# Attention value products of both key-value heads together at the end of a tile, with one 512-wide split and a second buffer of transposed probabilities

## Chip, cores and metric

One NeuronCore of one Trainium2 chip runs the kernel. The metric is the time of one execution in microseconds (us), as the device measures it; lower is better. A core has five engines that run their own instruction streams and wait for each other through semaphores: TensorE (PE in the profile; PEld are its weight loads), VectorE (DVE), ScalarE (ACT), GpSimd (POOL) and SyncE (SP, which here only issues DMAs).

## What is computed

A hybrid encoder layer on two sequences (1024 and 2048 positions, 1024 channels): RMS norm, a combined input projection, a Fourier mixer on half of the channels beside banded attention on the other half, an output projection with residual, then a second norm, a router and 16 experts, and a last norm. The part that matters here is the attention and what consumes it:

```python
s = einsum('bnqkgd,bnjkd->bnkgqj', qb, kb) * HEAD_DIM**-0.5 + bias     # 8 query heads, 2 kv heads, 3 key blocks
m = maximum(max(s), sink);  p = exp(s - m);  denom = sum(p) + exp(sink - m)
o = einsum('bnkgqj,bnjkd->bnqkgd', (p / denom), vb)
x = x + concat(fourier, o) @ w_out
h = rmsnorm(x, norm_ffn);  logits = h @ w_router
```

Matrix products of activations by weights are kept exact to about fp32 by splitting each operand into a high and a low part and making three products (`three_pass`, lines 115 to 119).

## The kernel before

The kernel is a chain of scopes: `mixer_in`, `fourier`, `attend_and_mix`, `routing`, `experts`. The change lies in `attend_and_mix` (from line 777), which works through 24 tiles of 128 query positions, numbered b = 0 to 23; the 2048-position sequence comes first (b 0 to 15), the other after it (b 16 to 23). The first and the last tile of a sequence (b 0, 15, 16, 23) see two key blocks, all others three (`tiles_of`).

Each tile is done in two halves, kv = 0 and kv = 1, one for each key-value head with its four query heads; below they are called the first and the second half of a tile. Each engine has its own loop over b and kv, in which the order of the calls is written out by hand; nothing reorders it. The loop is a software pipeline: in the half (b, kv) the scores of the *next* half are made, the probabilities of this half are transposed, and the rows of tile b-1, b-2 and b-3 are at later stages. PE's order in a half (lines 1204 to 1228) is:

1. `scores` of the next half, heads 0 to 2 (lines 1135 and 1136);
2. `mix` of tile b-1, output columns c = kv, weight blocks k = 0 to 2 (three products each, lines 117 to 119);
3. `scores` of the next half, head 3. It waits until DVE has read head 0 of the same half out of its bank, as there are three score banks (`S`, line 813);
4. `turn_probs` (line 1159): transposes of this half's probabilities, key blocks 0 and 1; `mix` k = 3 to 5; key block 2; `mix` k = 6 and 7. Block k = 4 (`FG`) is the first that reads attention results, and waits for their split;
5. for b of 3 and more, `partial` of tile b-3 in the first half, `route` of tile b-3 in the second (lines 1191 and 1200): the router's product;
6. `values` (line 1170): the attention value products of this half, from the transposed probabilities `pt_sb` and the tile's values into 256 columns of PSUM bank `VB`. Each key block has two matmuls, one for each pair of heads, on 64 output rows each; in fp32 each is two instructions in the trace, so three key blocks make 12;
7. `turn_rows` of tile b-2 (line 1180): four transposes of a half of that tile's normed rows `h2_sb`. It waits for `h2_done`, which DVE sets at the end of `norm_rows` (line 1092).

DVE's order in a half (lines 1103 to 1123): `o_lo`, the low part of the attention result of the half before (line 1063); `add_max` of the next half, four heads (line 1038), each after its scores; `statistics`; then, in the first half only, `variance` of tile b-2 (line 1081), `f_lo` of tile b (line 1068) and `norm_rows` of tile b-2, which waits for GpSimd's inverse root (line 911), makes four Newton steps (lines 98 to 101) and writes the normed rows (line 1092); then `add_x` (line 1076) and `normalise` of the next half (lines 1054 to 1057).

ACT's order in a half (lines 999 to 1026): `o_hi`, the high part of the attention result of the half before (line 980); `rows_out`; in the first half `squares` of tile b-2; `split_hi` of tile b+1; in the first half `f_hi`; `probs_out` (line 956), which copies the transposed probabilities from PSUM into the one buffer `pt_sb`; `exps` of the next half around them; `partial_out` or `logits_out`. GpSimd makes low parts of queries and keys (`split_lo`, lines 902 and 905) and the inverse roots. SP issues the loads and stores of each tile (lines 877 to 887).

`w_out.raw` (line 667) is the staging buffer of the output weights: its last block is split by ACT and DVE in the first half of tile 0 (lines 1026 and 1123), and after that the buffer is not used.

Of the kernel before, what the change touches and what calls it, by code (L numbers as in the profile page):

```python
# [22 lines left out]
F32 = mybir.dt.float32  # L23
# [753 lines left out]
def attend_and_mix(nc, inputs, mixT, f_keep, x2_rows, gain, g_ffn, w_router, x2, h2, logits):  # L777
# [4 lines left out]
    with ctx:  # L782
# [6 lines left out]
        k_hi, k_lo = (sb(n, [2 * DH, NKV, BAND], F32R) for n in ("k_hi", "k_lo"))  # L789
        probs = sb("probs", [P, NKV, GH, BAND])  # L790
        mx, nm, es, esum, rs, den, gate = (sb(n, [P, NKV, GH]) for n in ("mx", "nm", "es", "esum", "rs", "den", "gate"))
        pt_sb = sb("pt", [P, 3, GH * P])
        m_hi, m_lo = sb("m_hi", [P, 2, KT, P], F32R), sb("m_lo", [P, 2, KT, P], F32R)
        x2_sb, h2_sb = x2_rows, sb("h2", [P, 2, D])
        junk = sb("junk", [P, D], BF16)
# [28 lines left out]

        def rows(kv):
            return slice(kv * DH, (kv + 1) * DH)

        def tiles_for(kv):
            return slice(FG + 2 * kv, FG + 2 * kv + 2)

        def wait(eng, sem_, value):
            if value > 0:
# [99 lines left out]
        @block.scalar  # L932
        def _(act):
            def split_hi(b, kv):
                act.wait_ge(qk_in[b % 2], 64 * (b // 2 + 1))
                wait(act, s_mm, ((b - 1) * NKV + kv + 1) * GH)
                act.activation(q_split[:, heads(kv)], q_raw[:, b % 2, heads(kv)], ACT.Copy).then_inc(qk_hi_done, 1)
                act.activation(k_hi[:, kv, keys(b)], k_raw[:, b % 2, kv, keys(b)], ACT.Copy).then_inc(qk_hi_done, 1)

            def exps(b, kv, chosen):  # L940
                u = b * NKV + kv
                act.wait_ge(stat, u * 2 + 1)
                for h in chosen:
                    act.activation(probs[:, kv, h, keys(b)], probs[:, kv, h, keys(b)], ACT.Exp, bias=nm[:, kv, h:h + 1],
                                   accum_out=rs[:, kv, h:h + 1]).then_inc(exp_done, 1)

            def sink_exp(b, kv):
                act.wait_ge(stat, (b * NKV + kv) * 2 + 2)
                act.activation(esum[:, kv], es[:, kv], ACT.Exp).then_inc(exp_done, 1)

            def probs_out(b, kv, i):
                n = turns["probs", b, kv, i]
                act.wait_ge(turn_mm, n + 1)
                if i == 0:
                    wait(act, pv_mm, b * NKV + kv)
                act.activation(pt_sb[:, i], turn_bank(n), ACT.Copy).then_inc(turn_out, 1)

            def rows_out(t, half):
                n = turns["rows", t, half]
                act.wait_ge(turn_mm, n + 1)  # L960
                if t:
                    act.wait_ge(turn_mm, turns["partial", t - 1] + 1)
                act.activation(h2T[:, half * 4:(half + 1) * 4].rearrange("p k n -> p (k n)"), turn_bank(n), ACT.Copy).then_inc(turn_out, 1)

            def partial_out(t):
                n = turns["partial", t]
                act.wait_ge(turn_mm, n + 1)
                if t:
                    act.wait_ge(turn_mm, turns["logits", t - 1] + 1)
                act.activation(part[:, :], turn_bank(n)[:, :P], ACT.Copy).then_inc(turn_out, 1)  # L970

            def logits_out(t):
                n = turns["logits", t]
                act.wait_ge(turn_mm, n + 1)
                act.activation(lg[:, order[t]], turn_bank(n)[:, :NE], ACT.Copy).then_inc(turn_out, 1)

            def o_hi(b, kv):
                act.wait_ge(pv_mm, b * NKV + kv + 1)
                wait(act, mm, 2 * (b - 1))
                act.activation(m_hi[:, b % 2, tiles_for(kv)].rearrange("p k n -> p (k n)"), ps[:, VB, :2 * P], ACT.Copy).then_inc(o_hi_done, 1)  # L980

            def f_hi(t):
                act.wait_ge(f_in[t % 2], 16 * (t // 2 + 1))
                wait(act, mm, 2 * (t - 1))
                act.activation(m_hi[:, t % 2, :FG], f_raw[:, t % 2], ACT.Copy).then_inc(f_hi_done, 1)

            def squares(t):
                act.wait_ge(x2_done, 2 * t + 2)
                wait(act, sq, t)
                act.activation(junk[:, :], x2_sb[:, t % 2], ACT.Square, accum_out=ssq[:, t % 2:t % 2 + 1]).then_inc(sq, 1)  # L990

            split_hi(0, 0)
            split_hi(0, 1)
            f_hi(0)
            exps(0, 0, range(GH))
            sink_exp(0, 0)
            for i in range(w_out.EARLY, KT - 1):
                w_out.split_hi(act, i)
            for b in range(TT + 3):
                for kv in range(NKV):  # L1000
                    ahead = divmod(b * NKV + kv + 1, NKV)
                    behind = divmod(b * NKV + kv - 1, NKV)
                    if 0 <= behind[0] < TT:
                        o_hi(*behind)
                    if behind[0] >= 2 and behind[0] - 2 < TT:
                        rows_out(behind[0] - 2, behind[1])
                    if kv == 0 and 0 <= b - 2 < TT:
                        squares(b - 2)
                    if b < TT - 1:
                        split_hi(b + 1, kv)  # L1010
                    if kv == 0 and 0 < b < TT:
                        f_hi(b)
                    if b < TT:
                        probs_out(b, kv, 0)
                        probs_out(b, kv, 1)
                    if ahead[0] < TT:
                        exps(*ahead, range(2))
                    if b < TT and tiles_of[b] == 3:
                        probs_out(b, kv, 2)
                    if 0 <= b - 3 < TT:  # L1020
                        (partial_out, logits_out)[kv](b - 3)
                    if ahead[0] < TT:
                        exps(*ahead, range(2, GH))
                        sink_exp(*ahead)
                    if b == 0 and kv == 0:
                        w_out.split_hi(act, KT - 1)

        @block.vector
        def _(dve):
# [27 lines left out]
                    dve.tensor_scalar(probs[:, kv, h, keys(b)], probs[:, kv, h, keys(b)], den[:, kv, h:h + 1], None,  # L1057
                                      ALU.mult).then_inc(normed, 1)

            def o_lo(b, kv):  # L1060
                dve.wait_ge(o_hi_done, b * NKV + kv + 1)
                half = m_hi[:, b % 2, tiles_for(kv)].rearrange("p k n -> p (k n)")
                dve.tensor_tensor(m_lo[:, b % 2, tiles_for(kv)].rearrange("p k n -> p (k n)"), ps[:, VB, :2 * P], half.bitcast(F32),
                                  ALU.subtract).then_inc(o_lo_done, 1)

            def f_lo(t):
# [36 lines left out]
            for b in range(TT + 3):  # L1103
                for kv in range(NKV):
                    ahead = divmod(b * NKV + kv + 1, NKV)
                    behind = divmod(b * NKV + kv - 1, NKV)
                    if 0 <= behind[0] < TT:
                        o_lo(*behind)
                    if ahead[0] < TT:
                        add_max(*ahead)  # L1110
                        statistics(*ahead)
                    if kv == 0 and 0 <= b - 2 < TT:
                        variance(b - 2)
                    if kv == 0 and 0 < b < TT:
                        f_lo(b)
                    if kv == 0 and 0 <= b - 2 < TT:
                        norm_rows(b - 2)
                    if 0 <= b - 1 < TT:
                        add_x(b - 1, kv)
                    if ahead[0] < TT:  # L1120
                        normalise(*ahead)
                    if b == 0 and kv == 0:
                        w_out.split_lo(dve, KT - 1)

        @block.tensor
        def _(pe):
# [11 lines left out]
            def mix(t, c, ks):  # L1138
                for k in ks:
# [1 line left out]
                        wait(pe, x2_done, 2 * (t - 1) + c + 1)  # L1141
                        pe.wait_ge(f_lo_done, t + 1)
                    if k == FG:
                        pe.wait_ge(o_lo_done, (t + 1) * NKV)
                    if t == 0 and c == 0:
                        pe.wait_ge(w_out.lo_done, k + 1)
                    cols = slice(c * 512, (c + 1) * 512)
# [12 lines left out]
                last.then_inc(turn_mm, 1)  # L1160

            def values(b, kv):
                u = b * NKV + kv
                if kv == 0:
                    pe.wait_ge(v_in[b % 2], 16 * (b // 2 + 1))
                wait(pe, o_lo_done, u)
                for i in range(tiles_of[b]):
                    pe.wait_ge(turn_out, turns["probs", b, kv, i] + 1)
                    for half in range(2):
                        last = pe.matmul(ps[rows(half), VB, :2 * P], v_sb[:, b % 2, i, rows(kv)], pt_sb[:, i, half * 2 * P:(half + 1) * 2 * P],  # L1170
                                         start=i == 0, stop=i == tiles_of[b] - 1)
                last.then_inc(pv_mm, 1)

# [30 lines left out]
            for b in range(TT + 3):  # L1204
                for kv in range(NKV):
# [16 lines left out]
                        mix(b - 1, kv, range(6, KT))  # L1222
                    if 0 <= b - 3 < TT:
                        (partial, route)[kv](b - 3)
                    if b < TT:
                        values(b, kv)
                    if 0 <= b - 2 < TT:
                        turn_rows(b - 2, kv)

# [862 lines left out]
```

## Time and profile before

| | us |
|---|---|
| three runs: lowest, median, highest | 2916.84, 2921.19, 2921.61 |
| profiled execution, its own time | 2922.34 |
| its span, first to last instruction | 2920.7 |
| mean granted TensorE clock (1 is 2.4 GHz, 0.5 is 1.2 GHz) | 0.971 |
| PE busy in the span | 2749.4 (94%) |
| DVE, ACT, POOL busy in the span | 1469.6, 1188.2, 369.0 |
| `attend_and_mix` in the span, about | 552 to 1097 |

A row of the timeline view gives the start from the span's start, the duration, engine, line, operation and tiles, and in square brackets the idle time of that engine before it and what ended it. Rows of equal instructions that follow each other are merged with their count; the duration then runs from the first start to the last end. Matmuls overlap: the next starts before the last has ended.

### The profile page before, as it was taken

What the parts mean: (1) busy time and instruction counts of PE and PEld (TensorE: products, weight loads), DVE (VectorE), ACT (ScalarE), POOL (GpSimd) and SP (SyncE); (2) the same over time, 40 slices, a digit from 0 to 9 for tenths busy, and PEclk for the clock granted to TensorE, in tenths of its full rate; (3) what the DMA queues carried; (4) which work ended last, traced back from release to release, by engine and by line L of the source; (5) the groups of instructions that cost most, each with busy time, mean ns of one, the idle gap of its engine ahead of it and who ended that gap; (6) DMA issues with size and microseconds to landing.
All of it is one profiled execution on the core that took longest, in us unless ns stands there. A gap on an engine that the chain in (4) does not pass through costs nothing.

```text
span 2920.7 us, 42282 instructions
## 1 busy us (share of the span) xinstructions
PE 2749.4 (94%) x15505; PEld 2449.5 (84%) x15505; DVE 1469.6 (50%) x2855; ACT 1188.2 (41%) x2076; POOL 369.0 (13%) x300
## 2 busy tenths in 40 slices
PE   7999998799999991699999999999999999999996
PEld 6888877678888870699999999999999999999995
DVE  4343324466676747545444444544444454454358
ACT  4222215656666640243343343334334334433333
POOL 0000000222222210110111110111011111101100
PEclk9999999899999995899999999999999999999998
DMA  5223337644545422344554454554454445445545
GB/s 169 84 90 110 115 120 229 223 130 131 142 137 142 138 81 96 122 142 141 161 158 147 151 145 147 168 158 136 142 179 138 147 147 161 154 145 158 149 175 223
DMA packets 244260, 425.91 MB, mean 146 GB/s; under 512 B 12187, under 2 KB 92996, under 8 KB 243668
## 3 DMA queue, kind: packets, MB, share of 16 engines
q1 hardware_dynamic: 219140, 354.55, 37.0%
q0 software_dynamic: 25040, 70.33, 9.8%
q8 instruction: 45, 0.74, 0.1%
q14 instruction: 35, 0.29, 0.0%
HBM read 334.97 MB, written 91.96 MB: 146 GB/s over the span
## 4 chain that ended last, share of the span: by engine, by line
PE 57%; DVE 2%; issue 0%; DMA 0%; POOL 0%; ACT 0%; DVEq 0%; POOLq 0%; ACTq 0%
PE p_psum L117 18%; PE p_psum L119 18%; PE p_psum L118 18%; PE p_psum L1911 2%; PE p_psum L1898 1%; DVE we_raw L1841 1%; DVE we_raw L1827 0%; DMA p_xe<-h,p_idx_next 0%; DVE p_onehot L1738 0%; DVE p_xe L1827 0%; PE p_psum L2002 0%; PE p_psum L2001 0%; DVE p_hot L1805 0%; POOL p_xe L1617 0%; DVE p_xe L1841 0%
## 5 line engine op out<-in xcount | busy, mean ns | idle before, releaser
L1286 DVE TENSOR_TENSOR we_lo<-we_raw,we_hi 128x1024 fp32r<-128x1024 f32 x384 | 466.9, 1224 | 596.8 <-ACT we_hi L1281 596.2
L117 PE MATMUL p_psum<-p_xT_hi,we_hi 128*128 128x384 f32 x2048 | 693.0, 338 | 0.0
L119 PE MATMUL p_psum<-p_xT_hi,we_lo 128*128 128x384 f32 x2048 | 685.3, 335 | 0.0
L118 PE MATMUL p_psum<-p_xT_lo,we_hi 128*128 128x384 f32 x2048 | 685.0, 334 | 0.0
L1281 ACT ACTIVATE we_hi<-we_raw 128x1024 fp32r<-128x1024 f32 x384 | 400.9, 1056 | 5.8 <-DMA we_raw<-w_gate 5.6
L118 PEld LDWEIGHTS p_psum<-p_xT_lo,we_hi 128*128 128x128 f32 x2048 | 384.7, 188 | 0.6
L117 PEld LDWEIGHTS p_psum<-p_xT_hi,we_hi 128*128 128x128 f32 x2048 | 384.4, 188 | 0.6
L119 PEld LDWEIGHTS p_psum<-p_xT_hi,we_lo 128*128 128x128 f32 x2048 | 384.4, 188 | 0.0
L117 PE MATMUL p_psum<-we_hi,p_hid_hi 128*128 128x512 f32 x768 | 300.2, 391 | 0.0
L119 PE MATMUL p_psum<-we_hi,p_hid_lo 128*128 128x512 f32 x768 | 299.0, 389 | 0.0
L118 PE MATMUL p_psum<-we_lo,p_hid_hi 128*128 128x512 f32 x768 | 298.8, 389 | 0.0
L1667 ACT ACTIVATE p_hid_hi<-p_mid 128x384 fp32r<-128x384 f32 x128 | 67.6, 528 | 340.7 <-DVE p_mid L1778 340.7
L117 PE MATMUL p_psum<-p_h_hi,p_w_hi 128*128 128x512 f32 x480 | 188.1, 392 | 0.0
L118 PE MATMUL p_psum<-p_h_lo,p_w_hi 128*128 128x512 f32 x480 | 187.3, 390 | 0.0
L119 PE MATMUL p_psum<-p_h_hi,p_w_lo 128*128 128x512 f32 x480 | 187.3, 390 | 0.0
L1693 ACT ACTIVATE p_mid<-p_psum,p_gate_cur 128x512 f32<-128x512 f32 x90 | 62.0, 688 | 307.2 <-PE p_psum L119 176.9
L1636 POOL DMA_INDIRECT x_left<-p_mid,p_idx_cur x45 | 79.0, 1755 | 838.3 <-issue 838.3
L1677 ACT ACTIVATE p_mid<-p_psum 128x384 f32<-128x384 f32 x128 | 63.0, 493 | 287.7 <-PE p_psum L119 287.5
L119 PEld LDWEIGHTS p_psum<-we_hi,p_hid_lo 128*128 128x128 f32 x768 | 144.2, 188 | 30.0
L118 PEld LDWEIGHTS p_psum<-we_lo,p_hid_hi 128*128 128x128 f32 x768 | 144.2, 188 | 29.5
L117 PEld LDWEIGHTS p_psum<-we_hi,p_hid_hi 128*128 128x128 f32 x768 | 144.2, 188 | 29.5
L1738 DVE TENSOR_TENSOR p_onehot<-onehot_row,pos_m 128x1024 bf16<-128x1024 bf16 (+1 forms) x96 | 100.3, 1045 | 76.3 <-PE p_psum L1898 74.3
(244 smaller groups left out, 4293.3 us busy)
## 6 DMA issues: line engine op xcount, KB each, us to landing
we_raw<-w_gate SPq DMA_DIRECT2D x32, 2048.0 KB, 7.9
we_raw<-w_up SPq DMA_DIRECT2D x32, 2048.0 KB, 8.4
we_raw<-w_down SPq DMA_DIRECT2D x32, 2048.0 KB, 8.4
rows<-x POOLq DMA_DIRECT2D x12, 1024.0 KB, 6.6
turned<-p_w_raw SPq DMA_DIRECT2D x24, 512.0 KB, 4.0
in_q_raw<-zT SPq DMA_DIRECT2D x48, 256.0 KB, 4.7
rows<-x SPq DMA_DIRECT2D x24, 512.0 KB, 5.6
h<-p_h SPq DMA_DIRECT2D x24, 512.0 KB, 2.6
```

The lines of the kernel that those rows point to most:

```text
L117: pe.matmul(out, lhi, rhi, start=first, stop=False)
L118: pe.matmul(out, lhi, rlo, start=False, stop=False)
L119: return pe.matmul(out, llo, rhi, start=False, stop=last)
L1281: act.activation(self.hi[:, n % self.HL, ks], self.raw[:, n % self.RAW, ks], ACT.Copy).then_inc(self.hi_done, 1)
L1286: dve.tensor_tensor(self.lo[:, n % self.HL, ks], self.raw[:, n % self.RAW, ks], self.hi[:, n % self.HL, ks].bitcast(F32), ALU.subtract).th ...
L1636: pool.indirect_dma_start(out=x2[half], out_offset=bass.IndirectOffsetOnAxis(ap=idx_cur[:, st:st + 1], axis=0), in_=y[:, st, :], in_offset ...
L1667: act.activation(hid_hi[:, half * FT + j], hid[:, j % 2], ACT.Copy).then_inc(hid_hi_done, 1)
L1677: act.activation(sg[:, j], ps[:, j, :SLOTS], ACT.Silu).then_inc(sg_done, 1)
L1693: act.activation(y[:, st], ps[:, 4 * half + st], ACT.Copy, scale=gate_cur[:, st]).then_inc(y_done[half], 1)
L1738: dve.tensor_tensor(onehot[:, :, :width], onehot_row[:, :width].unsqueeze(1).to_broadcast([P, BATCH, width]), pos_m[:, tiles, bass.ds(e, 1 ...
L1841: dve.scalar_tensor_tensor(out=row(t), in0=row(t), scalar=rstd[:, t:t + 1], in1=gain, op0=ALU.mult, op1=ALU.mult).then_inc(scaled, 1)
L1911: last = pe.transpose(ps[:, k, st * P:(st + 1) * P], xe[:, st, k * P:(k + 1) * P], ident[:, :])
```

## The change

The value products of the first half are no longer made in the first half; PE makes those of both halves one behind the other in the second half, at the place where it made the second half's alone. The two halves write columns 0 to 255 and 256 to 511 of the bank `VB`. So that the first half's transposed probabilities live until then, `pt_sb` gets a second buffer, laid over `w_out.raw`; ACT waits once, before it writes there for the first time, until DVE has split the last weight block (`w_out.lo_done`). `probs_out` waits for the value products of the same half of the tile before, and no longer for those of the half before. ACT's and DVE's splits of the attention result (`o_hi`, `o_lo`) are done once for each tile over 512 columns, at the start of the next tile's first half, in place of twice over 256 columns.

```diff
-        pt_sb = sb("pt", [P, 3, GH * P])
+        pt_sb = [sb("pt", [P, 3, GH * P]), w_out.raw[:, :].rearrange("p a n -> p (a n)")[:, :3 * GH * P].rearrange("p (i n) -> p i n", n=GH * P)]
...
             def probs_out(b, kv, i):
                 n = turns["probs", b, kv, i]
                 act.wait_ge(turn_mm, n + 1)
-                if i == 0:
-                    wait(act, pv_mm, b * NKV + kv)
-                act.activation(pt_sb[:, i], turn_bank(n), ACT.Copy).then_inc(turn_out, 1)
+                if i == 0 and b:
+                    act.wait_ge(pv_mm, (b - 1) * NKV + kv + 1)
+                if b == 0 and kv == 1 and i == 0:
+                    act.wait_ge(w_out.lo_done, KT)
+                act.activation(pt_sb[kv][:, i], turn_bank(n), ACT.Copy).then_inc(turn_out, 1)
...
-            def o_hi(b, kv):
-                act.wait_ge(pv_mm, b * NKV + kv + 1)
+            def o_hi(b):
+                act.wait_ge(pv_mm, (b + 1) * NKV)
                 wait(act, mm, 2 * (b - 1))
-                act.activation(m_hi[:, b % 2, tiles_for(kv)].rearrange("p k n -> p (k n)"), ps[:, VB, :2 * P], ACT.Copy).then_inc(o_hi_done, 1)
+                act.activation(m_hi[:, b % 2, FG:].rearrange("p k n -> p (k n)"), ps[:, VB], ACT.Copy).then_inc(o_hi_done, 1)
...
-                    if 0 <= behind[0] < TT:
-                        o_hi(*behind)
+                    if kv == 0 and 0 <= b - 1 < TT:
+                        o_hi(b - 1)
...
-            def o_lo(b, kv):
-                dve.wait_ge(o_hi_done, b * NKV + kv + 1)
+            def o_lo(b):
+                dve.wait_ge(o_hi_done, b + 1)
...
-                    if 0 <= behind[0] < TT:
-                        o_lo(*behind)
+                    if kv == 0 and 0 <= b - 1 < TT:
+                        o_lo(b - 1)
...
                     if k == FG:
-                        pe.wait_ge(o_lo_done, (t + 1) * NKV)
+                        pe.wait_ge(o_lo_done, t + 1)
...
             def values(b, kv):
-                u = b * NKV + kv
                 if kv == 0:
                     pe.wait_ge(v_in[b % 2], 16 * (b // 2 + 1))
-                wait(pe, o_lo_done, u)
+                wait(pe, o_lo_done, b)
...
-                        last = pe.matmul(ps[rows(half), VB, :2 * P], v_sb[:, b % 2, i, rows(kv)], pt_sb[:, i, half * 2 * P:(half + 1) * 2 * P],
+                        last = pe.matmul(ps[rows(half), VB, kv * 2 * P:(kv + 1) * 2 * P], v_sb[:, b % 2, i, rows(kv)], pt_sb[kv][:, i, half * 2 * P:(half + 1) * 2 * P],
...
-                    if b < TT:
-                        values(b, kv)
+                    if b < TT and kv == 1:
+                        values(b, 0)
+                        values(b, 1)
```

## Rows read from the trace of the kernel before

**Rows 1.** Page, busy time and share of the span, instructions.

```profile
PE 2749.4 (94%) x15505; PEld 2449.5 (84%) x15505; DVE 1469.6 (50%) x2855; ACT 1188.2 (41%) x2076; POOL 369.0 (13%) x300
```

**Rows 2.** Windows: stretch and length, busy time of each engine, clock, DMA share, GB/s.

```profile
574.60:578.00 3.40, 0.90 (x5) 0.54 (x5) 3.40 (x14) 1.29 (x4) 1.96 (x2) 1.00 0.94 161
578.00:581.40 3.40, 3.40 (x17) 2.07 (x15) 1.38 (x7) 2.18 (x5) 0.74 (x1) 0.50 0.30 88
...
588.20:591.60 3.40, 3.40 (x10) 2.63 (x9) 1.19 (x5) 1.94 (x6) 0.00 (x0) 0.50 0.03 11
...
602.00:1050.00 448.00, 447.93 (x2844) 364.63 (x2843) 311.92 (x1071) 288.26 (x769) 114.50 (x105) 1.00 0.49 135
```

**Rows 3.** Timeline of PE: end of tile 11 and first half of tile 12.

```profile
819.09 1.51 PE L1170 MATMUL p_psum<-p_pt,in_v 128*64 128x256 f32 x12
820.53 0.66 PE L1180 MATMUL p_psum<-in_ident,p_h 128*128 128x128 f32 x4
820.94 0.42 PE L1135 MATMUL p_psum<-p_k_hi,p_q_split 128*128 128x384 f32 x1
...
824.35 0.34 PE L1136 MATMUL p_psum<-p_k_lo,p_q_split 128*128 128x384 f32 x1
...
829.43 1.09 PE L1191 MATMUL p_psum<-p_h2T,p_wr 128*64 128x128 f32 x16
830.35 1.47 PE L1170 MATMUL p_psum<-p_pt,in_v 128*64 128x256 f32 x12
831.75 0.65 PE L1180 MATMUL p_psum<-in_ident,p_h 128*128 128x128 f32 x4
832.16 0.42 PE L1135 MATMUL p_psum<-p_k_hi,p_q_split 128*128 128x384 f32 x1
```

**Rows 4.** Timeline of DVE in the first half of tile 12.

```profile
822.43 0.42 DVE L1063 TENSOR_TENSOR p_m_lo<-p_psum,p_m_hi 128x256 fp32r<-128x256 f32 x1
822.77 0.61 DVE L1038 CUSTOM_DVE_ANT_0 p_probs<-p_psum,in_bias,in_sink 128x384 f32<-128x384 f32 x1
...
824.74 0.61 DVE L1038 CUSTOM_DVE_ANT_0 p_probs<-p_psum,in_bias,in_sink 128x384 f32<-128x384 f32 x1 [0.25 <-issue]
...
825.79 0.15 DVE L1081 TENSOR_SCALAR p_var<-p_ssq 128x1 f32<-128x1 f32 x1
...
826.98 0.16 DVE L98 TENSOR_TENSOR p_newton<-p_rstd 128x1 f32<-128x1 f32 x1 [0.44 <-POOL p_rstd L911]
827.18 1.25 DVE L99 TENSOR_TENSOR p_newton<-p_newton,p_var 128x1 f32<-128x1 f32 x1
...
828.65 0.87 DVE L101 TENSOR_TENSOR p_rstd<-p_rstd,p_newton 128x1 f32<-128x1 f32 x1
829.55 1.28 DVE L1092 SCALAR_TENSOR_TENSOR p_h<-rows,p_rstd,row 128x1024 f32<-128x1024 f32 x1
```

**Rows 5.** Timeline, first half of tile 2: PE rows, then DVE's.

```profile
613.59 1.52 PE L1170 MATMUL p_psum<-p_pt,in_v 128*64 128x256 f32 x12
615.17 0.63 PE L1180 MATMUL p_psum<-in_ident,p_h 128*128 128x128 f32 x4
...
613.74 1.28 DVE L1092 SCALAR_TENSOR_TENSOR p_h<-rows,p_rstd,row 128x1024 f32<-128x1024 f32 x1
```

**Rows 6.** Timeline of PE, value products of two key blocks in tile 23.

```profile
1070.30 1.08 PE L1170 MATMUL p_psum<-p_pt,in_v 128*64 128x256 f32 x8
```

**Rows 7.** Timeline, ends of the first halves of tiles 14 and 16.

```profile
872.62 1.28 DVE L1092 SCALAR_TENSOR_TENSOR p_h<-rows,p_rstd,row 128x1024 f32<-128x1024 f32 x1
...
875.10 0.66 PE L1180 MATMUL p_psum<-in_ident,p_h 128*128 128x128 f32 x4
...
912.58 1.28 DVE L1092 SCALAR_TENSOR_TENSOR p_h<-rows,p_rstd,row 128x1024 f32<-128x1024 f32 x1
...
914.04 0.66 PE L1180 MATMUL p_psum<-in_ident,p_h 128*128 128x128 f32 x4
```

**Rows 8.** Timeline, second half of tile 11: PE rows, then DVE's.

```profile
810.49 0.42 PE L1135 MATMUL p_psum<-p_k_hi,p_q_split 128*128 128x384 f32 x1
...
813.71 0.34 PE L1135 MATMUL p_psum<-p_k_hi,p_q_split 128*128 128x384 f32 x1
...
812.23 0.42 DVE L1063 TENSOR_TENSOR p_m_lo<-p_psum,p_m_hi 128x256 fp32r<-128x256 f32 x1
...
813.11 0.08 DVE L1038 DVE_READ_ACCUMULATOR2_ANT p_mx<- 128x1 f32 x1
```

**Rows 9.** Timeline of PE, score rows of head 3 in the second half of tile 0 and the first half of tile 1.

```profile
577.47 0.45 PE L1135 MATMUL p_psum<-p_k_hi,p_q_split 128*128 128x384 f32 x1 [2.50 <-DVE p_mx L1038]
...
586.77 0.44 PE L1135 MATMUL p_psum<-p_k_hi,p_q_split 128*128 128x384 f32 x1 [1.82 <-DVE p_mx L1038]
```

More of the change, by code:

```diff
@@ L826, in rows @@
             return slice(kv * DH, (kv + 1) * DH)
-        def tiles_for(kv):
-            return slice(FG + 2 * kv, FG + 2 * kv + 2)
         def wait(eng, sem_, value):
@@ L1058, in normalise @@
                                       ALU.mult).then_inc(normed, 1)
-            def o_lo(b, kv):
-                dve.wait_ge(o_hi_done, b * NKV + kv + 1)
-                half = m_hi[:, b % 2, tiles_for(kv)].rearrange("p k n -> p (k n)")
-                dve.tensor_tensor(m_lo[:, b % 2, tiles_for(kv)].rearrange("p k n -> p (k n)"), ps[:, VB, :2 * P], half.bitcast(F32),
+            def o_lo(b):
+                dve.wait_ge(o_hi_done, b + 1)
+                high = m_hi[:, b % 2, FG:].rearrange("p k n -> p (k n)")
+                dve.tensor_tensor(m_lo[:, b % 2, FG:].rearrange("p k n -> p (k n)"), ps[:, VB], high.bitcast(F32),
                                   ALU.subtract).then_inc(o_lo_done, 1)
@@ L1105, in _ @@
                     ahead = divmod(b * NKV + kv + 1, NKV)
-                    behind = divmod(b * NKV + kv - 1, NKV)
-                    if 0 <= behind[0] < TT:
-                        o_lo(*behind)
+                    if kv == 0 and 0 <= b - 1 < TT:
+                        o_lo(b - 1)
                     if ahead[0] < TT:
```

## The prediction

> **What bounds the kernel now.** The busy times come first: PE 2749.4 of 2920.7 us, DVE half of the span, ACT 41% [rows 1]. That share is an average, so the stage with the change is read next. From 602 to 1050 us, tiles 2 to 22, PE is busy 447.93 of 448.00 us at the full clock of 2.4 GHz, while DVE works 312 us and ACT 288 us of it [rows 2]. PE is the bound there, and it waits for almost nothing. So the change can win only what it takes out of PE's stream, and it loses wherever it makes PE wait. Work taken from DVE or ACT is worth nothing by itself. Whatever this stage gains or loses reaches the end in full, because the logits that it makes are the input of the routing scope, which starts after it.
>
> Then PE's timeline is read for one tile [rows 3]. The first half of tile 12 runs from 820.94 to 832.16 us and ends with the router's product at 829.43, the value products at 830.35, the transposes of normed rows at 831.75. Beside it stands DVE's timeline [rows 4]: the normed rows that these transposes need are ready at 829.55 + 1.28 = 830.83. The reader is to see that PE gets there only 0.92 us later, and that the 1.40 us of value products in front are what covers this wait. The change takes them away from just there.
>
> **What moves on PE.** The product count is unchanged. Value products of three key blocks take 12 instructions, those of two take 8; 1.51 - 1.08 = 0.43 us lies between [rows 3, 6], which makes 1.29 us for 12 and 0.86 us for 8. This is what the second half of each tile gets, behind the router's product, since the transposed probabilities of the first half have long been there. The first half would lose 1.40 us, if nothing held it up.
>
> A change of shape on PE costs something: from the first value product to the transposes are 1.40 us where 12 products alone make 1.29, so about 0.11 for going from 64 output columns back to 128 [rows 3]. The Trainium skill, "TensorEngine Tiling (Array Packing)", section Key Properties, says that changing the tiling mode drains the engine; by that page, with one stretch of 64-column products in place of two, each of 24 tiles would save two changes, about 24 x 0.22 = 5 us as an estimate. The rows speak against counting it so: from tile 3 on the router's product, itself 64 columns wide, stands in the first half directly ahead of the value products [rows 3], so the first half changes shape twice with and without them. The saving is left to tiles 0 and 1, 0.2 us each; in tile 2 PE waits anyway.
>
> **The wait that appears.** Can DVE be earlier with the normed rows? Its chain in the first half is: four score additions, the last at 824.74 after 0.25 us of idle time; statistics; variance at 825.79; the low part of the Fourier rows; 0.44 us for GpSimd; the Newton steps, two of them stretched to 1.25 and 0.87; the norm until 830.83 [rows 4]. The last addition waits for PE: the score product of head 3 ends at 824.35 + 0.34 = 824.69 [rows 3]. It stands 3.75 us behind the start of the half, where the order is untouched, so DVE cannot start its chain sooner, and the norm ends 829.55 + 1.28 - 820.94 = 9.89 us behind the start, as before. That DVE's split of attention results becomes one of 512 columns is covered by the same 0.25 us and by an earlier start: the normalisation ahead of it comes 1.3 us earlier against the start of the half, because the second half before has become longer.
>
> PE's reaction is in tile 2, where it already waits: the norm ends at 613.74 + 1.28 = 615.02, the transposes start at 615.17 [rows 5]: 0.15 us. So in the changed tile 12 they start at 830.83 + 0.15 = 830.98 in place of 831.75. The first half gets shorter by 0.77 us, not by 1.40; the second longer by 1.29. Each such tile costs **1.29 - 0.77 = 0.52 us**.
>
> **The sum over tiles.** Tiles 3 to 13 and 18 to 21 are like this one (of their rows one stands): 15 x 0.52 = 7.8. Tile 2 waits already, so its first half gains nothing and its second half pays all: 1.29. In tiles 14 and 22 the next tile has two key blocks, the norm ends earlier (873.90 against transposes at 875.10 [rows 7]), the first half gains 1.05 and the tile loses 0.24. Tile 16 has 0.18 us between norm and transposes [rows 7], so it gains 0.03 and pays 0.86: 0.83. Tiles 15 and 17 lie between, about 0.6 each. Tile 23 comes out even. Together 7.8 + 1.3 + 0.5 + 0.8 + 1.2 = 11.6 us.
>
> **Second halves.** They start 0.77 us earlier against the DVE work left over from the first half. In tile 11 the score product of head 3 starts 813.71 - 810.49 = 3.22 us into the half and needs the first addition, done at 813.11 + 0.08 = 813.19, or 2.70 us in [rows 8]. With 0.77 more and without the 0.34 us that the split took ahead of it (812.23 to 812.57 is the next start, as in rows 4 from 822.43 to 822.77) that becomes 3.13: still just in time. In tiles 14 and 22, where the next scores are shorter and the half starts a full 1.05 earlier, it may not be; I bound this by 0 and 0.4 us each and take 0.25, since the margin of 0.1 elsewhere is nearer to a wait than to slack: 0.5 in sum. Elsewhere a wait of up to 0.2 per tile is the upper bound, 15 x 0.2 = 3 us.
>
> **Start and end.** In tiles 0 and 1 PE waits for DVE: 2.50 us before 577.47 and 1.82 before 586.77 [rows 9]. The split leaves the path of the first wait, 0.34 us; two changes of shape are saved, 0.4. The products of the second half of tile 0 now fill part of the 1.82 us. After both waits the clock stands at 1.2 GHz for 3.4 us (578.00 and 588.20 [rows 2]), which costs half of it, 1.7. If the second one falls away, the start gains 2.4 in all; if the new idle time of some 1.6 us in the first half of tile 2 (613.59 to 615.17 without its products [rows 5]) brings one in its turn, 1.0 is lost. I take 0.7 gained. The once-only wait of ACT for the last weight block costs nothing: DVE makes that split before the half's transposes exist, PE being held by DVE at 577.47. The moved splits at the end of tile 23 are hidden by the mix products of four weight blocks, which PE makes before the first that reads them.
>
> SP's loads of values wait for the second half's products of a tile, as before, and are not moved against them. The second buffer removes a wait of ACT that does not bind: what it waited for was over before its transposes came.
>
> **Sum.** 11.6 + 0.5 - 0.7 = +11.4 us on 2922.34, the profiled execution's own time: 2933.7. The median of the runs is 1.15 lower, so **2932.6 us**. What a measurement of this kernel can tell from no change is about 0.2%, 5.8 us; this is 0.4%.
>
> **Rivals.**
> - *DVE delivers earlier, and the wait does not bind.* If something ahead of the chain moves with the earlier split, first and second half exchange 1.3 us and the sum is tile 2's 1.3 less the start's 0.7: about 2922, no change. Against it stands the idle time of 0.25 us before the last addition, which pins the chain to PE. Chance 0.08.
> - *Faster:* two changes of shape are saved in every tile, and the wait does not bind. Both are needed: the saving alone, 24 x 0.22 = 5.3 us, leaves 2927, within the range. With both, and the start's 2.4 at best, it is 2921.2 - 5.3 - 2.4 = 2913.5. It decides once the norm ends some 1.4 us ahead of the transposes; the rows show 0.92 [rows 3, 4]. Chance 0.03. That saving is what the Trainium skill's rule in "TensorEngine Tiling (Array Packing)", Key Properties, would give if each stretch of value products were counted.
> - *More waits:* second halves wait for the first score addition as well, up to 0.2 in each tile: 2936. Chance 0.15, inside the range.
> - *The clock falls with each wait of 0.5 us.* Each stretch of 3.4 us at 1.2 GHz costs 1.7, 20 of them 34: 2967. It fell after waits of 1.82 and 2.50 us [rows 2, 9]; waits of half a microsecond stand between full-speed work. Chance 0.04.
>
> **Chances and range.** My case has 0.66, with 2928 to 2935; the four rivals have 0.08, 0.03, 0.15 and 0.04; 0.04 is left for what I have not seen, 0.03 of it within and 0.01 faster. The range 2926 to 2939 takes in my case with the bounds of start and second halves and leaves out the first, second and fourth rival. Faster by over 0.2%: 0.03 + 0.01 = 0.04; within: 0.08 + 0.03 = 0.11; slower: 0.66 + 0.15 + 0.04 = 0.85.
>
> **What would show it.** In the changed profile the first half's transposes (line 1180) wait for DVE's line 1092, some 0.4 to 0.6 us in each of about 20 tiles, 1.6 in tile 2; PE's busy time in this stage drops below 100% although its instruction count is the same. A tile of the middle takes about 22.2 us from one second half's start to the next in place of 21.67 (810.49 to 832.16 [rows 8, 3]). The 12 products of the second half become 24 in 2.8 us. I am wrong if line 1092 ends more than 1.2 us ahead of where it ends now against the start of its half, or if the clock leaves 2.4 GHz in the middle of the stage.

## The result, and the profile after

The changed kernel takes 2939.57 us (median of 6 runs, 2935.62 to 2942.2) beside 2921.27 us before: ratio 1.0065, 95% interval 1.0054 to 1.0076. Measured again beside three experiments it took 2936.78 us, ratio 1.0060 (1.0044 to 1.0075). It is slower, as forecast; but 18.3 us slower where 11.4 were forecast, and 0.6 us above the top of the range. The second measurement lies inside the range, so the side of 2939 on which a median falls is within the spread of the runs; that the sum was too small is not, as 11.4 us, or 0.4%, lies below both intervals.

The profiled execution is at 2935.62 us of its own time, only 13.3 above that of before. Part of this has nothing to do with the change: the execution of before ran at 1.2 GHz near 56 us, long ahead of the attention, and this one did not. So the stage itself is compared, from the first score product to the last router product. First window rows (as in [rows 2]) of before, then of after; then the stage's first and last PE rows, before and after:

```profile
55.80:59.10 3.30, 3.30 (x15) 3.11 (x14) 0.00 (x0) 0.78 (x1) 0.00 (x0) 0.50 0.28 101
```

```profile
55.80:59.10 3.30, 3.30 (x17) 2.74 (x16) 0.00 (x0) 1.03 (x1) 0.00 (x0) 1.00 0.32 108
```

```profile
558.95 0.55 PE L1135 MATMUL p_psum<-p_k_hi,p_q_split 128*128 128x256 f32 x1 [7.66 <-POOL p_k_lo L905]
...
1096.02 0.61 PE L1200 MATMUL p_psum<-p_fold,p_part 128*128 128x16 f32 x2 [0.38 <-ACT p_part L970]
```

```profile
555.78 0.55 PE L1133 MATMUL p_psum<-p_k_hi,p_q_split 128*128 128x256 f32 x1 [7.67 <-POOL p_k_lo L902]
...
1109.47 0.61 PE L1197 MATMUL p_psum<-p_fold,p_part 128*128 128x16 f32 x2 [0.38 <-ACT p_part L969]
```

The stage took 1096.63 - 558.95 = 537.68 us and takes 1110.08 - 555.78 = 554.30: **16.6 us more**, within the interval of the ratio; a second profile of the changed kernel gives 554.0. PE has the same 15505 instructions and no longer works without gaps. The window row answers to the last of [rows 2], the timeline rows to [rows 3, 4]; in the changed kernel the line numbers of these rows lie one to three lower.

```profile
PE 2747.0 (94%) x15505; PEld 2446.8 (83%) x15505; DVE 1473.2 (50%) x2831; ACT 1184.4 (40%) x2052; POOL 372.5 (13%) x300
```

```profile
602.00:1050.00 448.00, 436.41 (x2749) 353.77 (x2744) 302.85 (x1019) 277.41 (x725) 113.80 (x102) 1.00 0.48 133
```

```profile
821.81 1.52 PE L1167 MATMUL p_psum<-p_pt,in_v 128*64 128x256 f32 x12
823.16 1.46 PE L1167 MATMUL p_psum<-in_wo_raw,in_v 128*64 128x256 f32 x12
824.55 0.66 PE L1177 MATMUL p_psum<-in_ident,p_h 128*128 128x128 f32 x4
824.97 0.42 PE L1133 MATMUL p_psum<-p_k_hi,p_q_split 128*128 128x384 f32 x1
...
828.37 0.34 PE L1134 MATMUL p_psum<-p_k_lo,p_q_split 128*128 128x384 f32 x1
...
833.45 1.09 PE L1188 MATMUL p_psum<-p_h2T,p_wr 128*64 128x128 f32 x16
835.01 0.63 PE L1177 MATMUL p_psum<-in_ident,p_h 128*128 128x128 f32 x4 [0.47 <-DVE p_h L1091]
...
828.76 0.61 DVE L1037 CUSTOM_DVE_ANT_0 p_probs<-p_psum,in_bias,in_sink 128x384 f32<-128x384 f32 x1 [1.12 <-issue]
...
833.58 1.28 DVE L1091 SCALAR_TENSOR_TENSOR p_h<-rows,p_rstd,row 128x1024 f32<-128x1024 f32 x1
```

The same half of tile 12 as before. The last score addition still starts right after its score product (828.71 to 828.76), now after 1.12 us of idle time in place of 0.25: DVE came earlier and waited longer. The normed rows are ready at 834.86, which is 9.89 us behind the half's start at 824.97, to the hundredth as before. PE has finished the router's product and stands still for 0.47 us. Both sets of value products stand together in the second half.

PE's list of waits from 600 to 1050 us, which was empty of such rows before (columns: engine, tile and line waiting, what released it, us in total, times, longest):

```profile
PE p_psum L1177 <- ACT p_part L969: 5.6, 12, 0.5
PE p_psum L1177 <- DVE p_h L1091: 4.4, 7, 1.5
PE p_psum L1133 <- DVE p_mx L1037: 1.5, 2, 1.3
```

The first two rows are one wait. ACT's copy of the router's product ends within 0.02 us of DVE's norm where it is named, but PE's transposes do not wait for it (by its semaphore count `turn_rows` needs only the copies up to the one before). In the first half of tile 14 they start at 879.26, before that copy ends at 879.12 + 0.28 = 879.40:

```profile
879.12 0.28 ACT L969 ACTIVATE p_part<-p_psum 128x128 f32<-128x128 f32 x1 [1.83 <-PE p_psum L1188]
...
879.26 0.63 PE L1177 MATMUL p_psum<-in_ident,p_h 128*128 128x128 f32 x4 [0.19 <-DVE p_h L1091]
```

From the starts of the transposes in the two timelines, tile by tile:

| part of the stage | forecast, us | measured, us |
|---|---|---|
| start, to tile 2's first transposes | -0.7 | +0.5 |
| tile 2, second half | +1.3 | +1.3 |
| 15 middle tiles | 15 x 0.52 = +7.8 | 15 x 0.60 = +9.0 |
| tiles 14 and 22 | +1.0 | +3.7 |
| tiles 15, 16, 17 | +2.0 | +1.9 |
| tile 23 | 0 | +0.2 |
| sum | +11.4 | +16.6 |

### The profile page after: what moved, and what is told of

Same layout as the page of the kernel before. It is cut to its first block, busy times and chain, and to the rows that moved or that the text cites. A ratio compares the mean times of both kernels' runs of the same rounds, so it can differ in the third digit from the quotient of the medians.

```text
span 2933.9 us, 42211 instructions
## 1 busy us (share of the span) xinstructions
PE 2747.0 (94%) x15505; PEld 2446.8 (83%) x15505; DVE 1473.2 (50%) x2831; ACT 1184.4 (40%) x2052; POOL 372.5 (13%) x300
## 4 chain that ended last, share of the span: by engine, by line
PE 57%; DVE 1%; DMA 1%; issue 0%; POOL 0%; ACT 0%; SPq 0%; DVEq 0%; POOLq 0%; ACTq 0%
PE p_psum L117 18%; PE p_psum L119 18%; PE p_psum L118 18%; PE p_psum L1909 1%; PE p_psum L1896 1%; DVE we_raw L1839 0%; DMA we_raw<-x_right 0%; DMA p_xe<-h,p_idx_next 0%; DVE we_raw L1825 0%; DVE p_onehot L1736 0%; DMA y<-we_raw 0%; PE p_psum L2000 0%; PE p_psum L1999 0%; POOL p_xe L1615 0%; DVE p_mid L1839 0%
```

## Where the forecast was too small

Timeline rows of DVE, GpSimd and PE in the second half of tile 14, and below them of DVE and GpSimd in that of tile 11, a middle one:

```profile
881.13 2.43 DVE L1056 TENSOR_SCALAR p_probs<-p_probs,p_den 128x384 f32<-128x384 f32 x4
882.08 1.27 POOL L899 TENSOR_TENSOR p_q_split<-in_q_raw,p_q_split 64x512 fp32r<-64x512 f32 x1 [4.29 <-ACT p_k_hi L935]
884.03 0.38 PE L1133 MATMUL p_psum<-p_k_hi,p_q_split 128*128 128x256 f32 x1 [1.33 <-DVE p_mx L1037]
...
814.32 1.41 DVE L1056 TENSOR_SCALAR p_probs<-p_probs,p_den 128x384 f32<-128x384 f32 x4
815.38 1.51 POOL L899 TENSOR_TENSOR p_q_split<-in_q_raw,p_q_split 64x512 fp32r<-64x512 f32 x1 [4.12 <-ACT p_k_hi L935]
```

DVE normalises four heads in 1.41 us, and starts one each 0.33. In tile 11 the fourth had started at about 815.32, 0.06 us ahead of GpSimd's split; GpSimd took 1.51 us in place of 1.27. In tile 14 the keys of the next tile are shorter, ACT finishes their high part 0.1 us sooner, GpSimd starts 0.05 us ahead of the fourth head, and it is DVE that takes 1.02 us longer. Behind it stands the first score addition, and behind that PE. The Trainium skill, "SBUF — State Buffer", section "SBUF: two separate sides", says that the two engines share a port pair as an exclusive lock, which some DVE instructions need and which whoever starts first holds for the whole instruction. The trace agrees in both orders on who waits; the loser ends a little sooner than a full wait would have it, in tile 14 DVE 0.21 us behind GpSimd (883.56 and 883.35), where one head alone takes 0.42. Before the change GpSimd came later, as ACT first made the second half's 256-column split, which the change removed.

The same happens in tile 1, where DVE meets two GpSimd instructions; then PE's row, and its wait in tile 2:

```profile
590.51 3.18 DVE L1056 TENSOR_SCALAR p_probs<-p_probs,p_den 128x384 f32<-128x384 f32 x4
```

```profile
594.29 0.44 PE L1133 MATMUL p_psum<-p_k_hi,p_q_split 128*128 128x384 f32 x1 [1.75 <-DVE p_mx L1037]
...
612.50 0.63 PE L1177 MATMUL p_psum<-in_ident,p_h 128*128 128x128 f32 x4 [1.53 <-DVE p_h L1091]
```

In the middle tiles the wait for the first score addition is too short for PE's list of waits. It shows in the weight load of the fourth score product (PEld); second half of tile 11, before and after:

```profile
813.48 0.19 PEld L1135 LDWEIGHTS p_psum<-p_k_hi,p_q_split 128*128 128x128 f32 x1
```

```profile
816.33 0.19 PEld L1133 LDWEIGHTS p_psum<-p_k_hi,p_q_split 128*128 128x128 f32 x1 [0.25 <-DVE p_mx L1037]
```

Before, this load ran 0.23 us ahead of its product, which starts at 813.71 [rows 8]. After, it stands until the addition is done (816.19 + 0.08 = 816.27), and the product starts at 816.35, only 0.02 us behind it.

## Experiments

Each is the changed kernel with the edit shown. "Stage" is from the first score product to the last router product of its profile.

**The value products back.**

```diff
-                    if b < TT and kv == 1:
-                        values(b, 0)
-                        values(b, 1)
+                    if b < TT:
+                        values(b, kv)
```

> The changed kernel with the value products of the first half put back at the end of the first half; the second buffer and the single 512-column split stay. Theory (the products were the cover of PE's wait for the normed rows): the waits ahead of the transposes of normed rows vanish, a middle tile takes 21.67 us again, and the time is that of the kernel before, 2917 to 2923 us. Rival (the 512-column split or the buffer over the weight staging costs the time): it stays at 2935 to 2942 us.

2922.02 us, ratio 1.0003 (0.9993 to 1.0012); stage 537.0 us; PE's list of waits from 600 to 1050 us is empty again. A middle tile takes 21.67 us, as expected. The rival is out: within the interval, the 512-column split and the second buffer cost nothing, and win nothing; where the products stand is the whole loss.

**GpSimd waits for the normalisation.**

```diff
                 wait(pool, power, b - 2)
+                if kv == 1 and b >= 1:
+                    pool.wait_ge(normed, b * NKV * GH)
```

> The changed kernel with one wait more: GpSimd starts the second half's split of queries and keys of the next tile only when DVE has normalised this half's probabilities. Theory (where PE waits 1.3 us for the first score addition, in the second halves of tiles 14 and 22, and 1.75 us in tile 1, DVE's normalisation has run beside GpSimd's split and taken 2.4 to 3.2 us in place of 1.41): the normalisation takes 1.41 us everywhere, the waits shrink to 0.3 us or less, the time falls by 3 to 4 us against the changed kernel, and the 0.46 us ahead of the normed rows stay. Rival (PE waits there because the scores of two key blocks are shorter and it arrives earlier): waits of 0.9 us or more stay in tiles 14 and 22, and the time falls by less than 1.5 us.

2933.71 us, ratio 1.0047 (1.0030 to 1.0063); stage 550.0, 4.3 less than the changed kernel's. Its DVE and GpSimd rows in tile 14, DVE in tile 1, and its waits:

```profile
879.98 1.41 DVE L1058 TENSOR_SCALAR p_probs<-p_probs,p_den 128x384 f32<-128x384 f32 x4
881.56 1.27 POOL L901 TENSOR_TENSOR p_q_split<-in_q_raw,p_q_split 64x512 fp32r<-64x512 f32 x1 [4.93 <-DVE p_probs L1058]
...
591.19 1.41 DVE L1058 TENSOR_SCALAR p_probs<-p_probs,p_den 128x384 f32<-128x384 f32 x4
```

```profile
PE p_psum L1179 <- ACT p_part L971: 6.5, 14, 0.5
PE p_psum L1179 <- DVE p_h L1093: 3.4, 5, 1.5
PE p_psum L1135 <- DVE p_mx L1039: 0.5, 2, 0.3
```

In tiles 1, 14 and 22 the normalisation takes 1.41 us, the waits of 1.3 are 0.3, that of 1.75 is gone, and those for the normed rows stay: the collision is the cause there.

**ACT's exponentials first.**

```diff
-                    if 0 <= b - 3 < TT:
-                        (partial_out, logits_out)[kv](b - 3)
                     if ahead[0] < TT:
                         exps(*ahead, range(2, GH))
                         sink_exp(*ahead)
+                    if 0 <= b - 3 < TT:
+                        (partial_out, logits_out)[kv](b - 3)
```

> The changed kernel with one swap on ACT: the last two exponentials of the next half stand ahead of the copy of the router's product, not behind it. Theory: DVE's normalisation starts right after the residual addition, some 10.5 us into the first half in place of 11.2, so the second halves lose the 0.07 us of each middle tile and the 1.3 us of tiles 14 and 22; the 0.46 us ahead of the normed rows stay; 3 to 4 us less than the changed kernel. If instead the second halves do not wait for the first score addition, nothing changes (below 0.5 us).

2934.09 us, ratio 1.0052 (1.0036 to 1.0069); stage 549.1, 5.2 less, a little more than expected. The waits for the first score addition are gone from the list, and a middle tile takes 22.18 us in place of 22.27. Those for the normed rows are all there, 6.8 + 3.2 us in place of 4.4 + 5.6:

```profile
PE p_psum L1177 <- DVE p_h L1091: 6.8, 12, 1.5
PE p_psum L1177 <- ACT p_part L969: 3.2, 7, 0.5
```

**The transposes of normed rows later.** `turn_rows` of a half is called in the next half, behind `scores` of heads 0 to 2:

```diff
+                    behind = divmod(b * NKV + kv - 1, NKV)
+                    if 0 <= behind[0] - 2 < TT:
+                        turn_rows(behind[0] - 2, behind[1])
                     if mixing:
                         mix(b - 1, kv, range(0, 3))
...
-                    if 0 <= b - 2 < TT:
-                        turn_rows(b - 2, kv)
```

> The changed kernel with the transposes of normed rows moved on PE behind the first three score products of the next half, so that PE need not wait for the normed rows. Theory of one wait (only the normed rows hold PE up): the 0.46 us of each tile and the 1.5 of tile 2 vanish, 9 to 11 us less than the changed kernel. Theory of two waits (the second half's fourth score product waits for the first score addition, which DVE reaches 13.6 us after the start of the first half whatever PE does): PE comes there at about 13.2 and waits 0.5 us instead, and the time changes by less than 3 us.

2937.61 us, ratio 1.0057 (1.0041 to 1.0074); stage 552.8, only 1.5 less. The waits for the normed rows are gone and have come back one step later:

```profile
PE p_psum L1133 <- DVE p_mx L1037: 5.9, 17, 1.5
```

Two waits stand behind each other. In the changed kernel's middle tiles the second wait shows only in the weight load and as the 0.08 us by which a middle tile was forecast too small.

**Head 3 earlier.** In the first halves the fourth score product comes behind two weight blocks, not three:

```diff
+                    early = 2 if kv == 0 else 3
                     if mixing:
-                        mix(b - 1, kv, range(0, 3))
+                        mix(b - 1, kv, range(0, early))
...
-                        mix(b - 1, kv, range(3, 6))
+                        mix(b - 1, kv, range(early, 6))
```

> The changed kernel with only the fourth score product of the first halves 0.7 us earlier. Theory of two waits: the 0.46 us ahead of the normed rows vanish and come back as 0.4 to 0.5 us ahead of the second half's fourth score product, within 3 us of the changed kernel. Theory of one wait: 9 to 11 us less than the changed kernel.

2937.90 us, ratio 1.0056 (1.0040 to 1.0071): no less than the changed kernel. From one tile's transposes to the next tile's are 837.74 - 815.47 = 22.27 us, the same as in the changed kernel; the wait for the normed rows is left in one place, 17 waits for the score addition hold 6.8 us. The theory of two waits holds.

```profile
815.47 0.66 PE L1177 MATMUL p_psum<-in_ident,p_h 128*128 128x128 f32 x4
...
819.60 0.44 PE L1133 MATMUL p_psum<-p_k_hi,p_q_split 128*128 128x384 f32 x1 [0.33 <-DVE p_mx L1037]
...
837.74 0.66 PE L1177 MATMUL p_psum<-in_ident,p_h 128*128 128x128 f32 x4
```

**Both waits at once**, in two ways. With the transposes later and the exponentials first:

> The changed kernel with both moves: the transposes of normed rows behind the next half's first score products, and ACT's last exponentials ahead of the copy of the router's product. Theory of two waits: both are gone, PE is busy without a gap again, a middle tile takes 21.67 us less a little (21.5 to 21.7), and the time is 2917 to 2924 us. If it stays above 2930 us, a third wait or a longer product holds PE.

2924.88 us, ratio 1.0015 (1.0006 to 1.0024), 0.9 above the expected range; stage 541.2; no wait of PE from 600 to 1050 us. It does not come back wholly: a middle tile takes 21.8 us, 0.13 more than before without a gap that the trace shows, and the start is 0.5 longer. Where the 0.13 us go stays open.

With head 3 earlier and the exponentials first:

> The changed kernel with ACT's last exponentials ahead of the copy of the router's product, and in the first halves PE's fourth score product one weight block (0.7 us) earlier. Theory (DVE's chain to the normed rows is pinned to that score product, and the second half to the first score addition): the normed rows are ready 0.7 us earlier against the start of the half, the wait of 0.46 us in each tile is gone, no new one comes, and the time is 9 to 11 us below the kernel with the exponentials alone: 2923 to 2926 us. Rival (something else, such as GpSimd's inverse root or ACT's squares, sets when the normed rows are ready): waits of 0.3 us or more stay and the time stays above 2930 us.

2923.91 us, ratio 1.0008 (0.9999 to 1.0018); stage 538.2, 16.1 less than the changed kernel's. The middle tiles take 21.67 us again; one wait for the normed rows is left, 0.8 us in tile 2. So it is the score product of head 3 that sets when the normed rows are ready: with the product 0.7 us earlier the norm of tile 12 ends at 827.51 + 1.28 = 828.79, which is 9.19 us behind the half's start at 819.60 in place of 9.89, and the wait of 0.46 us is gone. The exponentials alone had left that wait as it was. The norm's row, and the window row beside that of [rows 2]:

```profile
827.51 1.28 DVE L1091 SCALAR_TENSOR_TENSOR p_h<-rows,p_rstd,row 128x1024 f32<-128x1024 f32 x1
```

```profile
602.00:1050.00 448.00, 447.09 (x2840) 365.99 (x2838) 308.72 (x1049) 284.81 (x749) 114.03 (x105) 1.00 0.49 134
```

And GpSimd's wait added:

> As the kernel before it, and GpSimd waits for DVE's normalisation in the second halves. Theory: the collision of tile 1 goes as well, 1.5 to 2 us; 2921 to 2924 us, level with the kernel before the change (ratio 0.999 to 1.001).

2923.16 us, ratio 1.0008 (0.9999 to 1.0017); stage 538.9. The expected gain at the start did not show. The collision of tile 1 is gone (1.41 us from 593.61), but in the profiled execution PE waits 2.31 us ahead of 584.75, where the run just above waits 0.31 us at the same product, and its clock then stands at 1.2 GHz from 585.2 to 588.6 us, where that run has 2.4 GHz. It is level with the kernel before within what can be told, and no kernel here is faster than that: in the middle of the stage PE has no gap left to win.

**The router's product beside the value products.** As with both moves (transposes later, exponentials first), but the router's product in the second half ahead of the value products, its fold one half later, the transposed rows in two buffers:

```diff
...
-                    if 0 <= b - 3 < TT:
-                        (partial, route)[kv](b - 3)
+                    if kv == 1 and 0 <= b - 3 < TT:
+                        partial(b - 3)
+                    if kv == 0 and 0 <= b - 4 < TT:
+                        route(b - 4)
...
```

> As the kernel with both moves, and the router's product of 64 output columns moved from the first half to the second, right ahead of the value products of the same shape (its last step a half later, a second buffer for the transposed rows). Theory (on a PE without gaps each change between 128 and 64 output columns costs 0.1 to 0.15 us, and this saves two in each of 21 tiles): a middle tile takes 21.35 to 21.5 us, the time is 4 to 7 us less than that of the kernel with both moves. Rival (PE's time is the sum of the products, whatever stands beside what): no difference, within 1.5 us.

2934.83 us, ratio 1.0044 (1.0031 to 1.0058): 10 us more than with both moves, a miss. Rows of PE with both moves, then with the router's product moved:

```profile
808.60 1.09 PE L1188 MATMUL p_psum<-p_h2T,p_wr 128*64 128x128 f32 x16
809.62 0.44 PE L1133 MATMUL p_psum<-p_k_hi,p_q_split 128*128 128x384 f32 x1
...
818.69 1.51 PE L1167 MATMUL p_psum<-p_pt,in_v 128*64 128x256 f32 x12
820.04 1.47 PE L1167 MATMUL p_psum<-in_wo_raw,in_v 128*64 128x256 f32 x12
821.43 0.45 PE L1133 MATMUL p_psum<-p_k_hi,p_q_split 128*128 128x384 f32 x1
```

```profile
816.32 0.34 PE L1141 MATMUL p_psum<-p_k_lo,p_q_split 128*128 128x384 f32 x1
816.75 0.63 PE L1184 MATMUL p_psum<-in_ident,p_h 128*128 128x128 f32 x4
...
824.88 1.09 PE L1195 MATMUL p_psum<-p_h2T,p_wr 128*64 128x128 f32 x16
825.81 1.46 PE L1174 MATMUL p_psum<-p_pt,in_v 128*64 128x256 f32 x12
827.10 1.46 PE L1174 MATMUL p_psum<-in_wo_raw,in_v 128*64 128x256 f32 x12
828.50 0.44 PE L1140 MATMUL p_psum<-p_k_hi,p_q_split 128*128 128x384 f32 x1
```

Apart, router and value products take 1.02 + 2.74 = 3.76 us up to the next product; together 828.50 - 824.88 = 3.62. By these rows a pair of changes of shape is worth 0.14 us, about half of what I had put on it. And the move repeats the mistake under study: it takes another 0.92 us off the first half, and PE is again at the normed rows before they are ready (0.43 us from the last score product to the transposes, where 0.17 is the usual step). In the second half the fourth score product is late again as well (0.45 us behind the product ahead of it, 819.09 to 819.54, where 0.23 is usual). A middle tile takes 22.25 us in place of 21.8, so what the saved changes alone do to the time stays open.

## Why the prediction was right, and where it was wrong

- **What bounds** was right: nothing that the change took from DVE and ACT showed in the time.
- **The wait that appears** was right in place and size: norm 9.89 us behind the half's start, waits of 0.46 us, 1.53 in tile 2. That the chain is pinned to head 3's score product, argued from 0.25 us of idle time, is shown by moving that product: 0.7 us earlier, and the norm ends at 9.19.
- **Second halves** was the step that failed. I had "still just in time" with a margin of 0.1 us for the middle tiles and 0.25 us each for tiles 14 and 22. The moment itself was right: in tile 11 the first addition is done at 816.27, 3.15 us into the half, where I had 3.13. But I held it against the start of the score product, and the wait stands ahead of its weight load, which had run 0.23 us before the product. So in the middle tiles there was no margin: their second halves grew by 1.36 us, not 1.29, together 1.2 us. In tiles 14 and 22 I moved the normalisation as a block of fixed length; with GpSimd's split started earlier it took 2.43 us in place of 1.41, and the tiles cost 1.8 us each: 2.7 us missed.
- **Start** failed in sign: +0.5 for -0.7. The fourth score product of tile 0's second half did come 0.34 us earlier (18.18 us behind the stage's start in place of 18.52), though the wait in front of it grew from 2.50 to 4.16 us. The second stretch at 1.2 GHz fell away. But the collision of tile 1 added 1.75 us, which I had not looked for: where GpSimd waits, the start takes 54.94 us, against 56.22 before and 56.72 in the changed kernel. The trace of before shows such a collision already, in the first half of tile 1, just ahead of the wait of 1.82 us [rows 9]; DVE's row, then GpSimd's:

```profile
583.42 2.42 DVE L1057 TENSOR_SCALAR p_probs<-p_probs,p_den 128x384 f32<-128x384 f32 x4
...
584.18 1.44 POOL L902 TENSOR_TENSOR p_q_split<-in_q_raw,p_q_split 64x512 fp32r<-64x512 f32 x1 [5.44 <-ACT p_k_hi L938]
```

- **The sum** missed 5.2 us, all but 0.1 of it in one direction.
- **The rivals**: more waits in the second halves came beside my case, not in its place, and at a price above the upper bounds that I gave (0.2 us per tile, 0.4 in tiles 14 and 22), in three tiles. The saved changes of shape did not show; the clock did not leave 2.4 GHz in the middle of the stage.
- **The range** ended at 2939.0 because it bounded the second halves by 0.2 and 0.4 us. What remains between 16.6 us in the stage and 18.3 in the medians lies within the spread of the runs, 5 to 7 us for either kernel.

## What to carry to other kernels

Work that looks free to move may be the cover of a wait: before taking it from a place, read when the data of the instruction behind it are ready, and what pins that moment; a wait that is removed shows the next one, which stood a few tenths behind it. When an engine's step starts earlier, look at what it runs beside: here DVE and GpSimd held each other up by most of an instruction, and 0.1 us decided which of them lost.

## What the runs showed that was not expected

- One DVE normalisation of 128 x 384 takes 0.42 us alone and 1.44 us when GpSimd's split has started 0.05 us before it; started 0.06 us after, the split takes 1.51 us in place of 1.27 and DVE loses nothing.
- PE's clock stood at 1.2 GHz for 3.4 us after a wait of 1.82 us before the change [rows 2, 9]. In the changed kernel waits of 1.85 us ahead of 583.98, of 1.75 ahead of 594.29 and of 1.53 ahead of 612.50 were followed by none: the window 577.20 to 1098.00 us is at 2.4 GHz throughout.

```profile
577.20:1098.00 520.80, 504.10 (x3158) 406.85 (x3155) 340.75 (x1138) 309.84 (x816) 124.01 (x111) 1.00 0.46 126
```
